# Transposing the local attention's output by transfers on SyncE's queue instead of on TensorE, in a hybrid decoder layer

### What does this kernel compute?

```python
def _layer(h, ln_mix, w_in, lb, hg_norm, sinks, w_out, ln_mlp, w_up, w_down, S0, ck=None, cv=None):
    xn = _rmsnorm(h, ln_mix)
    zq, zf, zi, zg, sq, sk, sv = _split(xn @ w_in)
    o_hg, S_new = _hgrn2(zq, zf, zi, zg, lb, hg_norm, S0)
    ...
        o_swa = _swa_prompt(q, k, v, sinks)        # softmax(q k / 8, sink) v, keys (t-128, t]
    ...
    h = h + jnp.concatenate([o_hg, o_swa], axis=-1) @ w_out
    u = _rmsnorm(h, ln_mlp) @ w_up
    h = h + jnp.square(jax.nn.relu(u)) @ w_down
    return h, S_new, k_buf, v_buf
```

### What does the change do?

For groups 1 to 7 (28 of 32 tiles) step `s4` leaves TensorE and ScalarE: SyncE issues a transposing transfer from `O_n` to `omT` at the same place of the list, and the readers of `omT` and the next writer of `O_n` wait for its landing. Group 0 and the samples keep the products. The banks that the short products share are dealt out anew, since the 28 transposes no longer take one.

```diff
-        elif k == "s4":
+        elif k == "s4" and s[1] == 0:
             shorts.append(("OT",) + r)
...
+    o_turned = [sig("o_turned%d" % i) for i in range(G)]
...
+    def rows_turned(g, j):
+        return act_short(("OT", g, j)) if g == 0 else o_turned[j]((g, j))
+    def rows_read(g, j):
+        return pe_short(("OT", g, j)) if g == 0 else o_turned[j]((g, j))
...
 # TensorE
-            elif k == "s4":
+            elif k == "s4" and g == 0:
...
-                e.wait_ge(*(dve_short(("PV", g, 1)) if g == SMP else act_short(("OT", g, j))))
+                e.wait_ge(*(dve_short(("PV", g, 1)) if g == SMP else rows_turned(g, j)))
 # ScalarE
-            elif k == "s4":
+            elif k == "s4" and g == 0:
 # VectorE, step s3 of the next tile
-                    e.wait_ge(*pe_short(("OT",) + pvt))
+                    e.wait_ge(*rows_read(*pvt))
 # SyncE
+            elif k == "s4" and g:
+                free_om(e, g, s[2])
+                e.wait_ge(*dve_short(("PV", g, s[2], 1)))
+                nc.sync.dma_start_transpose(out=om_of(g, s[2])[:, 4:8, :], in_=O_n).then_inc(*o_turned[s[2]].tick((g, s[2]), 16))
```

More of the change, by code:

```diff
@@ L1298, in dve_program @@
                 e.wait_ge(*pe_short(("R",) + u))
-                e.wait_ge(*(pe_short(("PV", g, 0)) if s[2] else pe_short(("OT", NG - 1, G - 1))))
+                e.wait_ge(*(pe_short(("PV", g, 0)) if s[2] else rows_read(NG - 1, G - 1)))
                 e.wait_ge(*pool_const("rsel"))
```

### Where does the old version spend its time?

The page is one execution under the profiler, slowest core; times in us unless marked ns, Lnnn a source line. Parts: engine busy times, 40 slices in busy tenths (PEclk is TensorE's granted clock), DMA queues, the critical chain, the costliest instruction groups (busy, mean ns, idle before and its releaser), DMA issues.

```text
span 1658.8 us, 28684 instructions; the slowest of 8 cores (1645.6 to 1658.8 us)
## 1 busy us (share of the span) xinstructions
PE 1530.5 (92%) x9301; PEld 759.4 (46%) x9301; DVE 869.5 (52%) x1894; ACT 682.6 (41%) x1251; POOL 154.2 (9%) x200
## 2 busy tenths in 40 slices
PE   5788799998999989999999989999999999888998
PEld 2344344444444444444444444444444454444553
DVE  2655666255743666336752676336752566465223
ACT  3566524444253533445253532444343542513131
POOL 3012111101100000000000010000000012141000
PEclk9799899999999999999999999999999999999999
DMA  9936866789667742437344653437234662985321
GB/s 205 256 98 144 230 126 174 166 208 264 187 179 189 269 158 110 165 140 267 126 145 141 237 208 133 152 148 271 102 118 149 220 205 74 307 242 197 128 102 64
DMA packets 73455, 290.61 MB, mean 175 GB/s; under 512 B 10944, under 2 KB 28352, under 8 KB 50496
## 3 DMA queue, kind: packets, MB, share of 16 engines
q1 hardware_dynamic: 59872, 254.70, 44.4%
q0 software_dynamic: 13440, 34.08, 12.8%
HBM read 276.18 MB, written 48.63 MB: 196 GB/s over the span
## 4 chain that ended last, share of the span: by engine, by line
PE 80%; DVE 5%; issue 5%; ACT 5%; DMA 4%; DVEq 0%; ACTq 0%; POOL 0%; SPq 0%; POOLq 0%
PE pb L607 36%; PE pb L762 26%; PE pb L749 7%; PE pb L615 4%; DMA XR<-x 2%; PE pb L628 1%; ACT s_junk L831 1%; PE pb L661 1%; PE pb L669 1%; PE pb L639 1%; DMA wr<-wall 1%; ACT s_rl L980 1%; PE pb L692 1%; DMA wr<-wbf 0%; DMA sg<-st 0%
## 5 line engine op out<-in xcount | busy, mean ns | idle before, releaser
L607 PE MATMUL pb<-s_hnT,wr 128*128 128x512 bf16 x2176 | 511.2, 384 | 13.0 <-DVE s_hnT L1093 10.5
L762 PE MATMUL pb<-wr,aT 128*128 128x512 bf16 x2112 | 476.2, 380 | 0.7
L607 PEld LDWEIGHTS pb<-s_hnT,wr 128*128 128x128 bf16 x2176 | 206.1, 99 | 246.6 <-issue 29.6
L762 PEld LDWEIGHTS pb<-wr,aT 128*128 128x128 bf16 x2112 | 203.2, 98 | 237.8 <-issue 6.2
L980 ACT ACTIVATE s_rl<-pb 128x512 bf16<-128x512 f32 (+1 forms) x288 | 160.9, 561 | 339.5 <-PE pb L607 327.9
L1243 DVE TENSOR_TENSOR aT<-s_rl 128x512 bf16<-128x512 bf16 (+1 forms) x288 | 126.4, 442 | 269.2 <-ACT s_rl L980 268.3
L1252 DVE SCALAR_TENSOR_TENSOR XR<-pb,s_hrs,XR 128x512 f32<-128x512 f32 x132 | 99.0, 750 | 262.1 <-PE pb L762 262.1
L607 PE MATMUL pb<-xnT,wr 128*128 128x512 bf16 (+1 forms) x1024 | 219.8, 362 | 5.1 <-DMA wr<-wall 3.1
L607 PEld LDWEIGHTS pb<-xnT,wr 128*128 128x128 bf16 x1024 | 95.6, 98 | 112.9 <-issue 9.4
L831 ACT ACTIVATE s_junk<-XR 128x1024 bf16<-128x1024 f32 x99 | 104.4, 1054 | 59.3 <-DVE XR L1252 35.3
L1394 POOL TENSOR_TENSOR s_S_bf<-s_Sst,s_dec 128x512 bf16<-128x512 f32 x31 | 32.4, 1046 | 840.4 <-DVE s_Sst L1213 775.7
(11 more groups left out here) (191 smaller groups left out, 1530.7 us busy)
## 6 DMA issues: line engine op xcount, KB each, us to landing
wr<-wbf SPq DMA_DIRECT2D x155, 1024.0 KB, 6.3
XR<-x SPq DMA_DIRECT2D x64, 512.0 KB, 9.0
wr<-wall POOLq DMA_DIRECT2D x58, 512.0 KB, 11.0
wbf<-wr SPq DMA_DIRECT2D x21, 1024.0 KB, 12.1
y<-XR SPq DMA_DIRECT2D x32, 512.0 KB, 8.9
wr<-wbf SPq DMA_DIRECT2D x7, 512.0 KB, 7.0
sg<-st SPq DMA_DIRECT2D x9, 256.0 KB, 7.9
ss<-sg SPq DMA_DIRECT2D x9, 256.0 KB, 3.6
```

The source lines that it names most:

```text
L607: ins = mm(bk[:, 0:TB], lhsT=W[:, h, k, :], rhs=src[:, k, :], start=k == 0, stop=k == 7)
L762: ins = mm(bk, lhsT=aT(g)[:, fl, j * 128:(j + 1) * 128], rhs=W[:, f, :], start=fl == 0, stop=fl == 15)
```

### How long did it take before?

| | us |
|---|---|
| median of 3 runs | 1835.09 |
| lowest, highest | 1661.71, 1899.74 |
| profiled execution, its own time | 1659.87 |
| span of its slowest core (1645.6 to 1658.8) | 1658.8 |
| TensorE busy (matmul) | 1530.5 (92%) |
| VectorE, ScalarE, GpSimd busy | 869.5, 682.6, 154.2 |
| transfers of queue q1 (SyncE's), share of 16 engines | 44.4% |
| chain that ended last: TensorE, VectorE, ScalarE, DMA | 80%, 5%, 5%, 4% |

### What happened to the run time?

Change in run time: +6.9%.

The changed kernel is slower: 1.0688 times the time before, 95% interval 1.0664 to 1.0711. In four of its six runs the cores of one die had a lower granted clock (0.79 to 0.91, against 0.95 to 0.96 on the other die); they took 1847.61 to 2012.39 us and are left out of that ratio, and the two others took 1777.26 and 1777.75 us.

A forecast was written before the change was run, and what follows sets the result against it. TensorE, busy for 92% of the span, was taken as the bound: 67 us of waits for the transfer less 23.8 us saved is 43 us more than 1659.87 us, so 1703 us, range 1640 to 1785 us.

The forecast's parts named there:

- What was taken away: On TensorE: transposes' busy time, 12.3 us, and wait for their input, 14.9 us, for 32 tiles; at most 23.8 us for 28.
- the copies taken off ScalarE: On ScalarE: losing 28 copies is worth nothing by itself, since that engine has room.
- the wait for the landing: TensorE before the projection: a 6 us landing makes half of 28 tiles wait 4.8 us, the others none; 67 us.
- short tiles: Tiles with 1.2 us between transposes and projection in TensorE's order; taken as half of the 28, waiting 4.8 us each.
- the plain 256 KB transfers: Smallest regular transfers of SyncE's queue, without reordering: 3.6 us to land; the assumed 6 us lies between this and 6.3 us.
- a weight load: In SyncE's queue: one issued just before makes a regular transfer land in 6.3 us, so 6 us was taken.
- The strongest way to the other side: At the projection: landing in 3.6 us, waits 34 us against 23.8 saved, 1670 us; chances 0.15 faster, 0.26 same.

### Why was the prediction wrong?

**The direction was right, the size was not.** Slower was forecast, by 43 us at 1703 us, with up to 1785 us thought possible. By the ratio of 1.0688 it is 114 us, and the kernel took 1777 to 1778 us, inside the range but far from the likeliest case.

**The main cause.** TensorE takes its steps in a fixed order and reaches the projection before the transposing transfer has landed, mostly since the transfer stands behind bulk transfers, loads of weights above all, in SyncE's program and queue. Its waits there are 118.0 us in 20 tiles, nine of them 98.5 us. Shown by holding back the transfers of weights and x that stand right ahead of it until it was issued, and changing nothing else: the waits fell to 36.5 us and the time from 1.0688 to 1.0156 times that of before (1686.0 us), some 88 of the 114 us. The transposing is not the cause: with plain copies in its place the kernel still took 1759.0 us, 1.0592 times that of before.

**What was taken away was sized about right.** The prediction gave at most 23.8 us for the transposes and TensorE's wait for their input. TensorE's rows after the change have 25.3 us less of both, and with the projection moved later in both kernels, so that nothing waits for the landing, the changed one is 16.7 us faster. That the copies taken off ScalarE, 16 us, are worth nothing by themselves was not tested, but TensorE's rows account for 116.3 of the 117.9 us without them.

**The failed step was the wait for the landing: 67 us were forecast and 118.0 us measured.** The prediction took one landing, 6 us, for all tiles, and let half of them have 1.2 us until the projection and half 7.1 us. Both halves of that step fail, and in opposite directions. The trace of before shows the time of each of the 28 tiles, from the start of its transposes to the start of its projection: five have 1.2 us, seven have 7.1 us or more, and sixteen lie between, at 2.8 to 6.3 us, as this one:

```profile
646.22 0.38 PE L692 MATMUL pb<-s_ident,s_O_n 128*128 128x128 bf16 x4 [0.40 <-DVE s_O_n L1181]
...
649.95 3.62 PE L749 MATMUL pb<-wr,s_omT 128*128 128x512 bf16 x16
```

With a landing of 6 us for each, these times add up to 49 us of waits, not 67. So the count of short tiles was too high, and it hid a part of the error in the landing; that 1777 us still fell into the range owes something to luck. The landing is not one number. With no bulk transfer ahead it is 2.5 us, less than assumed and less than the 3.6 us of the plain 256 KB transfers that the assumption started from; behind or beside bulk transfers it is up to 18.5 us, and the median of 4.7 us describes neither kind. And the two meet badly: the second tiles of groups 3 to 6 have no time at all, because their transfer is issued just behind the two weight loads that the same chain of products releases, while TensorE goes straight to the projection. These four waited 36.5 us, and 6.4 us with the loads held back. The prediction allowed for "a weight load" ahead as part of an average; it did not go through SyncE's order tile by tile, which tells which tile has which load in front of it.

**A term was missing.** The prediction priced the waits, but not the products behind them. After TensorE had stood for 7.75 us, the projection's products ran at a granted clock of 0.50 from 687.2 to 691.5 us, and its 16 products took 5.75 us instead of 3.61. Over all 464 products that is 128.5 us instead of 104.9, 23.6 us. It shrinks with the waits: with the bulk transfers held back it is 113.9 us.

**The strongest way to the other side did not come.** The prediction allowed that a landing as quick as the plain 256 KB one might give 1670 us, within 2%. This does not describe the kernel as changed, in which loads stand ahead of the transfer. The nearest to it is the kernel with the bulk transfers held back: landing 2.5 us in the median, 1.0156 times the time before, within 2%.

**What stays open.** Even then 36.5 us of waits remain. The longest, 8.65 us, is in a tile beside which GpSimd's queue moved 2.10 MB; nothing was run to take those loads away, so the share of that queue in the long waits of groups 1, 2 and 7 is not shown. No run moved the transfers to another engine's queue, and none separated the place in SyncE's program from the place in its queue.

### What carries over to other kernels?

A small transfer that an in-order engine waits for can cost its place in its queue more than its own duration: list what is issued in the microseconds ahead of it, and count the megabytes, for each place where it occurs. Take the time that it has from every tile of the trace, not from two. Work taken off the bounding engine pays only where the detour ends before that engine comes back for it; 25 us were saved here and 142 us of waits and slow products paid. Price the lower clock behind a wait as well. Here, moving the bulk loads behind the short transfer was worth some 88 us, and a plain copy in the place of the transposing transfer some 16 us.

### What did the runs show of the hardware?

The transposing transfer of 128x512 bf16 is nearly as quick as a plain copy of the same bytes: 2.4 against 2.0 us from issue to landing at the shortest, with an issue of 1.17 against 0.47 us on SyncE. The Trainium skill (Advanced Engine Details and Errata, X-Bar Transpose) says that on this chip such transfers are as fast as regular ones, with which these runs agree but for those 0.4 us and the longer issue.

Beside another queue the small packets moved slowly. The longest wait, 17.9 us, is for a transfer issued at 468.22 us, behind one 1 MB load and beside loads that GpSimd issued. DMA view of the changed kernel, 472 to 480 us:

```profile
DMA packets 450, 1.12 MB, mean 140 GB/s; under 512 B 219, under 2 KB 219, under 8 KB 419
...
q0 software_dynamic: 216, 0.82, 90.6%
q1 hardware_dynamic: 234, 0.30, 34.0%
```

SyncE's queue (q1), which holds the small packets, moved about one packet for each one of GpSimd's queue (q0), 0.30 MB against 0.82 MB in those eight microseconds. The transfer with the longest landing, 18.5 us, shows the same from 251 to 257 us: 261 packets of q1, 0.06 MB, beside 240 of q0, 0.85 MB. The Trainium skill (DMA: Bandwidth & Descriptors, Queues, rings and completion order) says that each DMA engine takes the queues in turn, one packet from each. The counts of these two stretches agree; from 480 to 482 us there were 355 packets of q1 beside 55 of q0, so they are not equal everywhere. With plain copies, which have 144 packets each instead of 544, the longest wait was 11.6 us, which fits, but no run separated it from the rest.
